# A decoder trunk on one core: a function table, first loads, PSUM banks and a key copy moved

## What was changed

ScalarE runs a square root on a dummy element as its first instruction. The queue of the first loads goes from `x` tile 1, meta, gains, sub-keys, weights to `x` tile 1, the first part of the weights, gains, sub-keys, meta, the other weights. The constants of GpSimd are made in another order with semaphores of their own for `ones` and `ident`, and the wait for all of them stands further on in each engine's program. The meta queries are projected into banks 2 and 3 in place of 6 and 7. VectorE's copy of tile 2's keys (`k_out(2)`) is done behind the fifth dot of the first group; it was ahead of the first.

```diff
...
         s_ev = sem("s_ev")
         s_grow = sem("s_grow")
         s_const = sem("s_const")
+        s_ones = sem("s_ones")
+        s_ident = sem("s_ident")
         s_constp = sem("s_constp")
         s_tr = sem("s_tr")
         s_setup = sem("s_setup")
...
         WO_CHUNK = {(0, 1): 0, (0, 2): 2, (1, 1): 4, (1, 2): 6}
 
         PBANK = {(1, "x"): 3, (0, "x"): 7, (0, "k"): 6, (1, "k"): 2, (1, "qa"): 0, (1, "qb"): 1, (2, "x"): 7, (2, "k"): 7,
-                 (2, "q"): 6, (0, "q"): 6}
+                 (2, "q"): 6, (0, "q"): 2}
         PCOLS = {"x": (1536, A_COLS), "k": (1024, 1536), "qa": (0, 512), "qb": (512, 1024)}
 
         def turn_bank(l, i, g, j):
...
         def attention_a():
 
             wo, pq = ("wo", (0, 2)), ("pq", (0, 2))
-            return ([(2, "pj", 2, "q"), (9, "pj", 0, "q")] +
+            return ([(2, "pj", 2, "q"), (4, "k_out", 2), (9, "pj", 0, "q")] +
                     [(k, "pick", 2, range(r, r + 1)) for k, r in zip((9, 10, 11, 12), range(4, 8))] +
                     blocks_work("pq", (0, 1), range(4, 8), (10, 11, 12, 13)) + [(14, "scores", 0, 1, 1)] +
                     [(15, "qk_a", 2, "q"), (15, "qk", 2, "q"), (17, "qk_b", 2, "q"), (18, "qkT", 2, "q"), (18, "qk_out", 2, "q"),
...
         @block.sync
         def _(sp):
             sp.dma_start(hx[:, 1, :], x[0, 0:P, :]).then_inc(s_x[1], 16)
-            sp.dma_start(hx[:META, 0, :], meta).then_inc(s_x[0], 16)
-            for n, g in enumerate((a_norm[0], kv_norm, b_norm[0], ffn_norm[0], ffn_norm[1])):
-                sp.dma_start(g_rows[8 * n:8 * n + 8, :], g.rearrange("(c p) -> c p", p=P)).then_inc(s_small, 16)
-            sp.dma_start(sk_rows, peer_subkeys.rearrange("l c k d -> k (l c) d")).then_inc(s_small, 16)
             w_rows = a_w_in[0].rearrange("(c p) n -> p c n", p=P)
-            for k, part in enumerate(("x", "k", "qa", "qb")):
+
+            def w_in(k, part):
                 a, z = PCOLS[part]
                 for hf in range(2):
                     c = slice(4 * hf, 4 * hf + 4)
                     w = w_q[:, c, a:z] if a < Q_COLS else w_r[:, c, a - Q_COLS:z - Q_COLS]
                     sp.dma_start(w, w_rows[:, c, a:z]).then_inc(s_win[2 * k + hf], 16)
+
+            w_in(0, "x")
+            for n, g in enumerate((a_norm[0], kv_norm, b_norm[0], ffn_norm[0], ffn_norm[1])):
+                sp.dma_start(g_rows[8 * n:8 * n + 8, :], g.rearrange("(c p) -> c p", p=P)).then_inc(s_small, 16)
+            sp.dma_start(sk_rows, peer_subkeys.rearrange("l c k d -> k (l c) d")).then_inc(s_small, 16)
+            sp.dma_start(hx[:META, 0, :], meta).then_inc(s_x[0], 16)
+            for k, part in enumerate(("x", "k", "qa", "qb")):
+                if k:
+                    w_in(k, part)
                 if part == "x":
                     sp.dma_start(RO[:META, 0, :], rope[0:META, :]).then_inc(s_rope, 16)
                     sp.dma_start(RO[:, 1:3, :], rope[META:T, :].rearrange("(i p) c -> p i c", p=P)).then_inc(s_rope, 16)
...
         @block.gpsimd
         def _(pool):
             c = Chain(pool, s_constp)
-            pool.memset(ident[:, :], 0.0)
+            pool.memset(ones[:, :], 1.0).then_inc(s_ones, 1)
+            c.do(pool.memset(ident[:, :], 0.0))
+            pool.affine_select(out=ident[:, :], in_=ident[:, :], compare_op=ALU.not_equal, fill=1.0, base=0,
+                               pattern=[[-1, P]], channel_multiplier=1).then_inc(s_ident, 1)
             pool.memset(XSEL[:, :], 0.0)
-            pool.memset(ones[:, :], 1.0)
             pool.memset(l_t[:, :], 0.0)
             pool.memset(BIAS0[:, :], 0.0)
             pool.memset(LATER[:, :], -MASKED)
             c.do(pool.iota(iota16[:, :], pattern=[[1, SEL]], base=0, channel_multiplier=0,
                            allow_small_or_imprecise_dtypes=True))
-            c.do(pool.affine_select(out=ident[:, :], in_=ident[:, :], compare_op=ALU.not_equal, fill=1.0, base=0,
-                                    pattern=[[-1, P]], channel_multiplier=1))
-
+            pool.wait_ge(s_ident, 1)
             pool.tensor_copy(XS[:GT, :].rearrange("p (h t) -> p h t", t=GT),
                              ident[:GT, :GT].unsqueeze(1).broadcast_to([GT, HEADS, GT]))
 
...
 
                 n, b, pj = NT[i], PBANK[i, part], PJ[i, part]
                 act.wait_ge(s_proj, PARTS[i, part])
+                if (i, part) == (0, "q"):
+
+                    act.wait_ge(s_pj, EVICTED[2, "q"])
                 if part == "q":
                     src, own = bank[:n, b:b + 2, :].rearrange("p b (h d) -> p (b h) d", d=P), hs if i else hs0
                     A(pj[:n, 0:8, :], src, ACT.Copy)
...
             gap = {"norm": norm, "qk": qk, "qk_out": qk_out, "soft_a": soft, "soft_d": soft_d, "turned": turned,
                    "pv": pv, "pq": pq, "scores": scores, "kv": kv, "bq": bq, "pj": project}
 
-            act.wait_ge(s_const, 2)
+
+            act.wait_ge(s_ones, 1)
+            A(GE[:, 0:1], ones[:, 0:1], ACT.Sqrt)
             norm("a", 1)
             norm("a", 0)
             project(1, "x")
...
             scores(0, 1, 0)
             gate_exp(0)
             qk(2, "k")
+            act.wait_ge(s_const, 2)
             for n in range(NG + 1):
                 if n:
                     gelu(n - 1, 1)
...
                     tt(hx[:META, 0, d], hx[:META, 0, d], bank[:META, 4, :], ALU.add)
                 tt(hx[:, i, d], hx[:, i, d], bank[:, 3 + 2 * m, :], ALU.add).then_inc(s_res, 1)
 
-            gap = {"norm": norm, "xT": xt, "qk_a": qk_a, "qk_b": qk_b, "pick": select, "soft_a": soft_a, "soft_b": soft_b, "soft_c": soft_c, "soft_d": soft_d,
+            gap = {"norm": norm, "xT": xt, "qk_a": qk_a, "qk_b": qk_b, "pick": select, "k_out": k_out, "soft_a": soft_a, "soft_b": soft_b, "soft_c": soft_c, "soft_d": soft_d,
                    "turned": turned, "res": res,
                    "xrow": xrow}
 
...
             index_out(1)
             project(0)
             qk(0, "k")
+            dve.wait_ge(s_const, 2)
             select(1)
             project(1)
             qk(1, "k")
...
             for p in range(ROUTE_STEPS):
                 route(0, p)
             qk(2, "k")
-            k_out(2)
             for n in range(NG):
                 x_row = XR[:, GROUPS[n][1], :]
                 for k in range(16):
...
             def put(dst, src):
                 return pe.transpose(dst, src, ident[:src.shape[0], :src.shape[0]])
 
-            pe.wait_ge(s_const, 2)
+            pe.wait_ge(s_ident, 1)
             pe.wait_ge(s_small, 96)
             put(bank[:, 0, 0:40], g_rows[:40, :])
             for m in range(4):
...
                         pe.wait_ge(s_relu, 2)
                         pe.wait_ge(s_pjd, COPIED[2])
                     elif (i, part) == (0, "q"):
-                        pe.wait_ge(s_pj, EVICTED[2, "q"])
+
+                        pe.wait_ge(s_ev, EVENTS[0, 1, "pq", 0] + 1)
                 for cc in chunks:
                     if cc % 4 == 0 and (i, part) in ((1, "x"), (0, "k"), (1, "qa"), (1, "qb")):
                         pe.wait_ge(s_win[2 * ("x", "k", "qa", "qb").index(part) + cc // 4], 16)
...
                     pe.wait_ge(s_xT, XTC[NORM[("f0", "f1")[l], i]])
 
                     pe.wait_ge(s_relu, 2)
+                if (l, i, m) == (0, 1, 8):
+
+                    pe.wait_ge(s_pj, EVICTED[0, "q"])
                 to = two_banks(e) if m % 4 == 0 else 2 + 2 * (e % 2)
                 ws = weights(b)
                 if (l, i) == (0, 1) and m < 4:
...
                     return
                 if k == 0 and n == 0:
 
-                    pe.wait_ge(s_pj, EVICTED[0, "q"])
+                    pe.wait_ge(s_pj, EVICTED[2, "q"])
                 elif k == 0 and n - 1 in ENDS:
                     pe.wait_ge(s_fin, FIN[l, i] - 1)
                 pe.wait_ge(s_DG, 16 * n + k + 1)
...
                              start=first, stop=k == (14 if n == NG - 1 else 15) and n in ENDS)
                 ins.then_inc(s_vused, 1)
 
+            pe.wait_ge(s_const, 2)
             for s in range(16 * NG + LAG):
                 if s >= LAG:
                     v_sum((s - LAG) // 16, (s - LAG) % 16)
```

## The computation

```python
h = jnp.concatenate([meta_tokens, x], axis=1)          # 16 + 256 rows of 1024, float32
def dsa_attention(hn, w_in, q_gain, k_gain, w_o, pos, topk):
    proj = hn @ w_in                                   # 1024 x 1860
    q, k, v, qi, ki, wi = jnp.split(proj, A_SPLITS, axis=-1)
    q = partial_rope(rms_norm(q, q_gain), pos)
    k = partial_rope(rms_norm(k, k_gain), pos)
    ...
def peer_ffn(hn, w_q, subkeys, u, v):
    ...                                                # 16 experts of 16384 per head and token
    u_sel = u[ic]                                      # gathered rows of 1024
    v_sel = v[ic]
    act = jax.nn.gelu(jnp.einsum('cd,ced->ce', xc, u_sel), approximate=False) * gc
    return jnp.einsum('ce,ced->cd', act, v_sel)
h = h + dsa_attention(rms_norm(h, a_norm), ...)
h = h + peer_ffn(rms_norm(h, ffn_norm), ...)
```

## Baseline

| what | value |
|---|---|
| time, median of 3 | 1647.43 us |
| profiled execution | 1647.84 us, span 1646.0 us |
| DMA moved, mean over the span | 382 GB/s |
| DMA moved, mean over 0 to 30 us | 327 GB/s |
| busy: TensorE, VectorE, ScalarE, GpSimd | 84%, 65%, 25%, 69% |
| first gather of `u` rows issued | 107.17 us |
| chain that ended last: TensorE, GpSimd, DMA | 27%, 26%, 26% |

### Profiler output for the unedited kernel

The page is one execution under the profiler, slowest core; times in us unless marked ns, Lnnn a source line. Parts: engine busy times, 40 slices in busy tenths (PEclk is TensorE's granted clock), DMA queues, the critical chain, the costliest instruction groups (busy, mean ns, idle before and its releaser), DMA issues.

```text
span 1646.0 us, 15171 instructions
## 1 busy us (share of the span) xinstructions
PE 1385.5 (84%) x4334; PEld 651.0 (40%) x4334; DVE 1069.1 (65%) x2780; ACT 406.0 (25%) x964; POOL 1130.0 (69%) x1079
## 2 busy tenths in 40 slices
PE   7989989999876799889888788887999777777777
PEld 3445633366422145333454245443466222222222
DVE  4579686674567675785645675677656666666644
ACT  2234232231221131332222221332312222222211
POOL 1028776777676777777766767777776767777774
PEclk9999999999999999999999999998999999999999
DMA  8169999999999999999999999999999999999998
GB/s 313 45 228 364 404 397 377 376 391 404 406 409 410 409 375 404 407 409 405 405 403 406 410 389 404 406 391 341 405 403 408 409 410 409 409 409 409 409 409 307
DMA packets 192130, 628.90 MB, mean 382 GB/s; under 512 B 19448, under 2 KB 23328, under 8 KB 192048
## 3 DMA queue, kind: packets, MB, share of 16 engines
q0 software_dynamic: 152064, 553.72, 85.6%
q1 hardware_dynamic: 39984, 74.22, 12.3%
HBM read 626.81 MB, written 1.05 MB: 381 GB/s over the span
## 4 chain that ended last, share of the span: by engine, by line
PE 27%; POOL 26%; DMA 26%; issue 10%; DVE 9%; ACT 2%; POOLq 0%; DVEq 0%; ACTq 0%
POOL arena L496 26%; DMA arena<-in_peer_v_dram,ids 22%; PE banks L1516 14%; DMA arena<-in_peer_u_dram,ids 4%; PE banks L1223 3%; DVE arena L1143 3%; PE banks L1356 2%; PE banks L1388 2%; PE banks L1168 1%; PE banks L1326 1%; PE banks L1358 1%; PE banks L1300 0%; PE banks L1379 0%; PE banks L1446 0%; DVE ndex_scores_and_softplus L1000 0%
## 5 line engine op out<-in xcount | busy, mean ns | idle before, releaser
L1516 PE MATMUL banks<-arena,diagonals 128*128 128x512 f32 (+1 forms) x2096 | 1002.7, 611 | 210.3 <-DMA arena<-in_peer_v_dram,ids 170.0
L1143 DVE SCALAR_TENSOR_TENSOR arena<-arena,x_rows 128x1024 f32<-128x1024 f32 x528 | 646.1, 1224 | 432.8 <-DMA arena<-in_peer_u_dram,ids 426.7
L496 POOL DMA_INDIRECT arena<-in_peer_u_dram,ids x528 | 563.2, 1067 | 274.6 <-issue 156.4
L496 POOL DMA_INDIRECT arena<-in_peer_v_dram,ids x528 | 562.2, 1065 | 229.1 <-issue 117.3
L1516 PEld LDWEIGHTS banks<-arena,diagonals 128*128 128x128 f32 (+1 forms) x2096 | 366.5, 189 | 765.0 <-issue 666.7
L757 ACT ACTIVATE diagonals<-ident,activations 128x128 f32<-128x128 f32 x512 | 156.5, 388 | 315.7 <-DVE activations L1124 315.7
L1388 PEld LDWEIGHTS banks<-x_norm_T,weight_blocks 128*128 128x128 f32 x960 | 119.4, 193 | 27.7 <-issue 26.8
L1388 PE MATMUL banks<-x_norm_T,weight_blocks 128*128 128x128 f32 (+1 forms) x960 | 120.7, 280 | 0.6 <-ACT heads_T L640 0.6
L749 ACT ACTIVATE gelu<-dots 128x8 f32<-128x8 f32 x66 | 13.7, 208 | 385.4 <-DVE arena L1143 385.2
L1356 PE MATMUL banks<-weight_blocks,heads_T 128*128 128x512 f32 x128 | 62.1, 601 | 0.1
L749 ACT ACT_TABLE_LOAD x42 | 53.9, 1283 | 0.7
(11 more groups left out here) (238 smaller groups left out, 851.5 us busy)
## 6 DMA issues: line engine op xcount, KB each, us to landing
weight_blocks<-in_peer_w_q_dram SPq DMA_DIRECT2D x64, 512.0 KB, 8.1
arena<-in_peer_u_dram,ids POOLq DMA_INDIRECT x528, 12.7
arena<-in_peer_v_dram,ids POOLq DMA_INDIRECT x528, 12.6
weight_blocks<-in_a_w_o_dram SPq DMA_DIRECT2D x16, 512.0 KB, 8.5
weight_blocks<-in_b_w_q_dram SPq DMA_DIRECT2D x16, 512.0 KB, 8.2
weight_blocks<-in_b_w_o_dram SPq DMA_DIRECT2D x16, 512.0 KB, 8.1
arena<-in_a_w_in_dram SPq DMA_DIRECT2D x6, 1024.0 KB, 13.6
weight_blocks<-in_kv_w_dram SPq DMA_DIRECT2D x8, 512.0 KB, 8.7
```

What stands on the lines that cost most here:

```text
L496: pool.indirect_dma_start(out=ring[:, slot, :], out_offset=None, in_=table, in_offset=bass.IndirectOffsetOnAxis(ap=ids[:, k:k + 1], axis=0 ...
L1143: stt(ring[:, slot, :], ring[:, slot, :], 1.0, x_row, ALU.mult, ALU.mult, accum_out=DOT[n % 2][:, k:k + 1]).then_inc(s_dots, 1)
L1516: ins = mm(bank[:w, 6 + m, :], DG[:, k, :w], ring[:, slot, 512 * m:512 * m + 512], start=first, stop=k == (14 if n == NG - 1 else 15) and ...
```

## On the chip

The kernel needs nearly the same time, 0.2% more.

The changed kernel took 1650.34 us (median of 42 runs) against 1647.16 us for the kernel before beside it (42 runs): ratio 1.002, 95% interval 1.0012 to 1.0027, so slower by 3.3 us (2.0 to 4.4). The profiled execution took 1652.15 us.

A forecast was written before the change was run, and what follows sets the result against it. The prediction took full DMA engines to pace the kernel from about 140 us. The opening's +2.6 us and the middle's -3.3 us summed to -0.7 us, about 1646.7 us, range 1643.0 to 1650.3.

The forecast's parts named there:

- The opening's mechanism: Before the first gather: small loads queue behind 1.3 MB of weights, so VectorE's first scaling moves from 8.70 to about 11.3, +2.6 us.
- The early table and the dropped wait: Opening: the 1.28 us table load leaves ScalarE's path, transposes skip GpSimd's constants; the root waits for VectorE, so nothing gained.
- such holes from 110 to 145 sum to some 3.3 us: First dots and meta queries: starting each about 4.5 us sooner fills DMA holes, so the stream gains 3.3 us.
- the slow side: Whole kernel: full queue leaves 0.5 us of the middle's gain, opening costs 3.5: 1650.5 us; slower by over 0.2%: 0.12.

## Review

### Why the prediction was wrong

**What the change cost, and the main cause.** The kernel became 3.3 us slower (1650.34 against 1647.16 us, ratio 1.002, interval 1.0012 to 1.0027) because the first weights were put ahead of the gains and sub-keys in the queue. TensorE transposes these small loads; the transposes began at 6.46 us before and at 9.59 us after, released by the sub-keys' load. VectorE scales its first sum of squares only behind them, and everything up to the first gather of expert rows followed: 107.17 to 110.72 us. With this new order alone, put into the kernel before, the first gather came at 110.57 us and the kernel took 1652.30 us against 1646.68 beside it, 0.32% more. With the old order put back into the changed kernel it took 1647.72 us, 0.06% over the kernel before (interval 0.07% under to 0.19% over).

**The opening's mechanism was right, its size too small.** I predicted that the small loads would land later behind the weights, and that VectorE would scale its first sum at about 11.3 us, 2.6 us late; it came at 11.80, 3.10 late. On top of this the first projection took 6.58 us in place of 6.10, which I had not counted. That makes 3.55 us at the first gather in place of 2.6.

**The early table and the dropped wait gained next to nothing, as predicted.** ScalarE loads the square root's function table ahead, and TensorE no longer waits for all of GpSimd's constants. So ScalarE squares `x` 2.1 us sooner and loads no table behind it, but the square root waits for VectorE. With the order of the loads put back, this part moved the scaling by 0.16 us, from 8.70 to 8.54.

**The step that failed: "such holes from 110 to 145 sum to some 3.3 us", taken as the gain of the middle.** The middle is the part of the change that projects the meta queries into other PSUM banks and copies the last tile's keys behind the fifth dot. The reasoning was that DMA paces the kernel, that it had holes there, and that dots and meta queries begun some 4.5 us sooner would fill them. Both did begin sooner, counted from the first gather, but the middle alone gained nothing that can be measured: 1646.96 us against 1646.68 (ratio 0.9999, 0.9988 to 1.0011), with 10.70 MB moved from 117 to 147 us against 10.42 MB before.

What the step missed is GpSimd, which issues the gathers. A gather that begins inside a dot (VectorE multiplying gathered rows with the tokens) ends 0.8 us after that dot does, up to 1.9 us in all in place of 0.94: the dot holds it. In the kernel before, late dots did cost time: of the 13 gathers of `u` rows ahead of the first gather of `v` rows, five waited for a dot to free their place in the ring where the rows land, 2.6 us in all, but none began inside a dot. With the middle alone that wait was gone and longer gathers took its place: the 13 together took 3.7 us over 0.94 us each, against 0.4 before, so that the first `v` gather came 0.75 us later after the first `u` gather, not sooner. Behind it, held gathers of 1.3 to 1.9 us stand in both kernels.

When the first 16 dots of that kernel were replaced by a maximum over the same row, as long but with one operand in SBUF and not two, gathers begun beside it took 0.94 us, DMA ran at 400 to 409 GB/s with no hole, and the kernel took 1641.27 us (ratio to the kernel before 0.9969, 0.9955 to 0.9982). That kernel leaves those dots out, so some experts chosen later differ, and what this does to its time is not separated. But the holes were there to be filled: 12.16 MB in the same 30 us is 1.74 MB more than before, 4.3 us, where I had summed 3.3 from shares of busy DMA time. The hold is what kept them open.

The Trainium skill has a rule for this (SBUF — State Buffer, section "SBUF: two separate sides"): VectorE and GpSimd share a pair of SBUF ports that is locked, not divided, and a VectorE operation with two SBUF inputs takes it against a GpSimd operation that reads SBUF. The traces agree: a gather, which reads its row numbers from SBUF, took 1.84 us when begun inside a dot with two operands in SBUF, and 0.94 us when begun inside a maximum with one.

**A sum that came out by luck.** For the slow side I had put 3.5 us for the opening and 0.5 us gained by the middle, 1650.5 us. That is close to the measured time, but its reason was that an already full queue hides the gain; the queue was not full (309 GB/s from 127 to 137 us with the middle alone, against 407 where those dots were left out).

**What stays open.** The order of the loads alone cost 3.6 to 7.1 us, the whole change 2.0 to 4.4. These intervals overlap, so whether the middle gives back a little when the start is late is not settled. The first projection's 16 matmuls took 6.10 us in the kernel before, 6.58 after the change and 7.41 with the old order of loads put back into it. Their starts show how: the first 5, 7 and 10 intervals are of 0.54 us or more, later ones of 0.27. It is the clock, as far as the traces tell. Where the kernel before runs its meta queries, spacings of 0.85 and 0.43 us, again in the ratio of two, go with a granted clock of 0.50 and 1.00, that is 1.2 and 2.4 GHz; and the first record of the granted clock, 1.00, stands at the moment when the first projection speeds up (17.1, 21.2 and 19.6 us). Why it rises at that moment in each kernel is not settled.

### What to carry to other kernels

Before a load is moved ahead in a queue, look at what is moved behind it and who waits for that: here the weights had not been waited for at all, and the loads behind them were the ones that the chain hung on. A hole in the DMA's share can be one of the issuing engine; read that engine's durations, not only its waits, before counting the hole as a gain: a wait that is taken away can come back as a longer instruction. Where GpSimd issued gathers here, VectorE's operations with two SBUF operands slowed them, and one operand less was worth 5.1 us where an earlier start was worth nothing measurable. The maximum that showed this does not compute the dot; a dot with one operand in PSUM, which the multiplication from a PSUM bank suggests, was not tried.

### What the runs showed of the hardware

The hold is one-sided in these traces. A gather that began first was not disturbed by a dot begun 0.04 us after it (0.94 us at 117.85 in the kernel before), and neither was that dot (1.21 us); only a gather begun inside a dot waits. In the whole trace of the kernel before, 425 gathers began inside a dot with more than 0.13 us of it to run. Of these 417 ended 0.81 to 0.82 us behind the dot, and seven, begun within 0.04 us of the dot's start, kept their 0.94 us; the last ended 0.86 us behind it. The Trainium skill (SBUF — State Buffer, section "SBUF: two separate sides") has whichever begins first hold the pair for its whole instruction, so by it that dot should have waited if the gather holds the pair at all; the measured row decides, and the dot did not wait.

The end of a held gather follows the dot's end alike in three kernels: 118.46 and 119.27 in the kernel after, 127.21 and 128.03 in the kernel before, 115.13 and 115.94 with the middle alone.
